# A mixture-of-experts decoder block in float32: the load queue reordered at one expert, the overflow list moved to experts 14 and 15, one load cut to rows and the last one in two

## What was changed

Four edits:

- At the turn the first half of gate/up 21 is issued ahead of the tail of 20, the second half stays behind it (`gu_part`).
- `LIST` is 7 instead of 12: the list's work stands around experts 14 to 16.
- Gate/up 2 comes in eight single k rows of 1.05 MB; each waits for the one k row of expert 0's product that was in its place (`row_used` for even rows, `gu_used` for odd ones), and PE waits for each row in expert 2.
- The last quarter of the tail of 31 (k 6 and 7) comes as two pieces of 524 KB, one for each k, with a semaphore each.

```diff
-LIST = 12
+LIST = 7
...
+            def gu_single_rows(e):
+
+                for j in range(GP):
+                    k = PK * j
+                    sp.wait_ge(row_used, j + 1)
+                    sp.dma_start(gu_ring[:, 1, k, :], gu_v[e, :, F2 * k:F2 * (k + 1)]).then_inc(row_in[j], 16)
+                    sp.wait_ge(gu_used[1], j + 1)
+                    sp.dma_start(gu_ring[:, 1, k + 1, :], gu_v[e, :, F2 * (k + 1):F2 * (k + 2)]).then_inc(gu_in[1][j], 16)
+
+            def gu_part(s, e, done, j):
+
+                sp.wait_ge(gu_used[s], done * 2 + (j + 5))
+                sp.dma_start(gu_half(s, j), gu_half_rows(e, j)).then_inc(guh_in[s][j], 16)
...
-            gu_quarters(1, 2, (1, 2, 3, 4))
+            gu_single_rows(2)
...
             head(TURN * 2, 0, TURN * 2 - 2)
+            gu_part(0, TURN * 2 + 1, TURN - 1, 0)
             tail(TURN * 2, TURN * 2 - 1)
-            gu_load(0, TURN * 2 + 1, TURN - 1)
+            gu_part(0, TURN * 2 + 1, TURN - 1, 1)
             head(TURN * 2 + 1, 1, TURN * 2 - 1)
...
             head(NE - 1, 1, NE - 3)
-            tail_quarters(NE - 1, NE - 2)
+            sp.wait_ge(dn_used, (NE - 2) * 2 + 2)
+            sp.dma_start(quarter_slot(0), quarter_rows(NE - 1, 0)).then_inc(tail_q[0], 16)
+            sp.wait_ge(y_ps, NE - 1)
+            for j in range(2):
+                sp.dma_start(dn_ring[:, 6 + j, :], dn_v[NE - 1, 1, :, D * (2 + j):D * (3 + j)]).then_inc(last_in[j], 16)
...
-                    if not halves and j % PK == 0:
+                    if rows_in and j % PK == 0:
+                        pe.wait_ge(row_in[j // PK], 16)
+                    if not halves and j % PK == (PK - 1 if rows_in else 0):
                         pe.wait_ge(gu_in[s][j // PK], loads * 16)
...
                     if j % freed == freed - 1:
                         ins.then_inc(gu_used[s], 1)
+                    elif rows_out:
+                        ins.then_inc(row_used, 1)
...
-                    if quarters and k in (4, 6):
+                    if last and k >= 6:
+                        pe.wait_ge(last_in[k - 6], 16)
+                    elif quarters and k in (4, 6):
                         pe.wait_ge(tail_q[k // 2 - 2], tails * 16)
...
-            expert(0, 1, 1, None, 1, 1, quarters=True, freed=PK)
+            expert(0, 1, 1, None, 1, 1, quarters=True, freed=PK, rows_out=True)
...
-            expert(2, 1, 2, 1, 2, 3, quarters=True, freed=PK)
+            expert(2, 1, 2, 1, 2, 3, quarters=True, freed=PK, rows_in=True)
...
-            down(NE - 1, 1, NE // 2, FINE + 2, quarters=True)
+            down(NE - 1, 1, NE // 2, FINE + 2, quarters=True, last=True)
```

More of the change, by code:

```diff
@@ L239, in build @@
         gu_used = [sem("gu_used0"), sem("gu_used1")]
+        row_in, row_used = [sem(f"row_in{j}") for j in range(GP)], sem("row_used")
+        last_in = [sem("last_in0"), sem("last_in1")]
         dn_used = sem("dn_used")
@@ L342, in gu_quarters @@
                     sp.dma_start(gu_slot(s, j), gu_rows(e, j)).then_inc(gu_in[s][j], 16)
+            def gu_single_rows(e):
[8 more added lines that the diff above has]
+                sp.dma_start(gu_half(s, j), gu_half_rows(e, j)).then_inc(guh_in[s][j], 16)
             def gu_load(s, e, done):
                 for j in range(2):
-                    sp.wait_ge(gu_used[s], done * 2 + (j + 5))
-                    sp.dma_start(gu_half(s, j), gu_half_rows(e, j)).then_inc(guh_in[s][j], 16)
+                    gu_part(s, e, done, j)
             def head(e, odd, earlier):
@@ L1223, in combine, with gate_up @@
                             ins.then_inc(bd_ps, 1)
-            def gate_up(n, s, loads, before, between=None, halves=False, freed=4):
+            def gate_up(n, s, loads, before, between=None, halves=False, freed=4, rows_out=False, rows_in=False):
                 if before is not None:
@@ L1257, in act_turned, with down @@
                 ins.then_inc(aT_ps, 1)
-            def down(n, odd, heads, tails, quarters=False):
+            def down(n, odd, heads, tails, quarters=False, last=False):
                 pe.wait_ge(aT_ok, n + 1)
```

## The program it belongs to

```
u = rms_norm(h); logits = u @ w_router + b_router; top 4, softmax over them -> gates
for e in 32 experts:
    hgu = tok @ w_gate_up[e] + b_gate_up[e]          # 1024 x 2048
    x_glu = min(hgu[:, 0::2], 7); x_lin = clip(hgu[:, 1::2], -7, 7)
    act = x_glu * sigmoid(1.702 * x_glu) * (x_lin + 1)
    acc += gate[:, e] * (act @ w_down[e] + b_down[e])   # 1024 x 1024
out = rms_norm(h + acc) without the meta tokens
```

## The kernel as it stood

| engine | busy us | share | instructions |
|---|---|---|---|
| PE (matmul) | 985.7 | 95% | 4760 |
| PE weight load | 394.9 | 38% | 4760 |
| DVE | 247.8 | 24% | 661 |
| ACT | 141.2 | 14% | 259 |
| POOL | 24.8 | 2% | 15 |

### One profiled run, no edit

How to read it: one execution, slowest core, us unless ns; L and a number is a source line. 1 busy time by engine, 2 the same in 40 slices (tenths; PEclk the granted TensorE clock), 3 DMA queues, 4 the chain that set the end, 5 groups by cost and what they waited for, 6 DMA issues and landing times.

```text
span 1032.4 us, 11631 instructions
## 1 busy us (share of the span) xinstructions
PE 985.7 (95%) x4760; PEld 394.9 (38%) x4760; DVE 247.8 (24%) x661; ACT 141.2 (14%) x259; POOL 24.8 (2%) x15
## 2 busy tenths in 40 slices
PE   9999999999999999999999999999999999999996
PEld 7888533333333332333333332333333333333332
DVE  6997411111111111011111110111111120111122
ACT  3235311111011110011100100111111100011112
POOL 0260000000000000000000000000000000000000
PEclk9999999999999999999999999999999998999999
DMA  8996799999999999999999999999999999999995
GB/s 245 322 405 262 278 404 427 428 427 433 430 430 427 427 432 434 433 429 430 432 430 425 431 431 437 429 376 429 430 431 435 427 434 429 430 428 428 429 424 210
DMA packets 44288, 419.63 MB, mean 406 GB/s; under 512 B 5980, under 2 KB 22508, under 8 KB 24805
## 3 DMA queue, kind: packets, MB, share of 16 engines
q1 hardware_dynamic: 43524, 418.90, 97.1%
q10 hardware_dynamic: 736, 0.34, 0.1%
HBM read 418.18 MB, written 1.05 MB: 406 GB/s over the span
## 4 chain that ended last, share of the span: by engine, by line
PE 65%; DMA 29%; DVE 2%; ACT 2%; issue 1%; SPq 0%; DVEq 0%; ACTq 0%
DMA dn_ring<-in_w_down 29%; PE bank L1239 27%; PE bank L1271 18%; PE bank L1078 6%; PE bank L1220 4%; PE bank L1195 3%; PE bank L1186 2%; PE bank L1099 1%; ACT reg L605 1%; PE bank L1256 1%; PE bank L1250 1%; PE bank L1034 0%; PE bank L1313 0%; DVE gu_ring L806 0%; PE bank L1151 0%
## 5 line engine op out<-in xcount | busy, mean ns | idle before, releaser
L1239 PE MATMUL bank<-gu_ring,reg 128*64 128x512 f32 x2048 | 447.3, 594 | 0.9 <-DVE reg L898 0.9
L1239 PEld LDWEIGHTS bank<-gu_ring,reg 128*64 128x64 f32 x2048 | 144.2, 137 | 301.0 <-issue 298.2
L1271 PE MATMUL bank<-dn_ring,reg 128*64 128x512 f32 x768 | 172.6, 596 | 25.5 <-DMA dn_ring<-in_w_down 20.9
L932 DVE TENSOR_SCALAR reg<-bank 128x256 f32<-128x256 f32 x64 | 24.2, 419 | 646.9 <-PE bank L1239 646.9
L1271 PEld LDWEIGHTS bank<-dn_ring,reg 128*64 128x64 f32 x768 | 53.7, 137 | 132.9 <-issue 99.9
L600 ACT ACTIVATE reg<-reg 128x512 f32<-128x512 f32 x30 | 18.9, 629 | 463.7 <-DVE reg L932 463.7
L1220 PE MATMUL bank<-reg 64*128 64x512 f32 x256 | 63.6, 615 | 1.0 <-DVE reg L981 0.9
L1271 PE MATMUL bank<-dn_odd,reg 128*64 128x512 f32 x256 | 58.5, 598 | 3.8 <-ACT reg L605 3.8
L1195 PE MATMUL bank<-xh,reg 128*64 128x512 f32 x256 | 60.4, 592 | 0.0
L1078 PE MATMUL bank<-reg,gu_ring 128*128 128x272 f32 (+1 forms) x256 | 58.5, 390 | 0.8 <-DVE reg L720 0.8
L1078 PEld LDWEIGHTS bank<-reg,gu_ring 128*128 128x128 f32 x256 | 48.5, 190 | 9.9 <-issue 0.9
(11 more groups left out here) (216 smaller groups left out, 436.1 us busy)
## 6 DMA issues: line engine op xcount, KB each, us to landing
gu_ring<-in_w_gate_up SPq DMA_DIRECT2D x48, 4096.0 KB, 31.9
dn_ring<-in_w_down SPq DMA_DIRECT2D x40, 2048.0 KB, 25.3
gu_ring<-in_w_gate_up SPq DMA_DIRECT2D x32, 2048.0 KB, 19.4
dn_odd<-in_w_down SPq DMA_DIRECT2D x16, 2048.0 KB, 29.3
dn_ring<-in_w_down SPq DMA_DIRECT2D x16, 1024.0 KB, 11.7
gu_ring<-in_w_in SPq DMA_DIRECT2D x16, 512.0 KB, 7.3
dn_ring<-in_w_out SPq DMA_DIRECT2D x4, 1024.0 KB, 8.3
xh<-in_x SPq DMA_DIRECT2D x2, 512.0 KB, 4.1
```

What stands on the lines that cost most here:

```text
L932: ins = V.tensor_scalar(half(xglu, b), glu_v[:, 0], 7.0, None, ALU.min)
L1239: ins = mm(gub[b][64 * h:64 * h + 64, :], xgT[:, j, :], gu_ring[:, s, j, 1024 * h + 512 * b:1024 * h + 512 * b + 512], start=False, stop=( ...
L1271: ins = mm(db[64 * h:64 * h + 64, :], actT[:, at:at + SLOTS], w[:, k, 512 * h:512 * h + 512], start=(k == 0), stop=(k == KD - 1))
```

## On the chip

The kernel needs nearly the same time, 0.22% less.

The changed kernel takes 1032.23 us (median of 15 runs, 1031.29 to 1035.24) against 1034.5 us (15 runs, 1033.24 to 1037.08): 2.3 us less, ratio 0.9978, 95% interval 0.9971 to 0.9984. A second set of 12 runs gave 1032.55 us, ratio 0.9979 (0.9970 to 0.9988). The prediction was 1031.9 us.

What follows compares the result with a forecast made beforehand. The weight stream bounds the kernel before the turn, PE after it, with 0.8 us margin. Gain 0.8 + 1.6 + 0.2 = 2.6 us: 1031.7 against the profiled execution, 1031.9 against the median; range 1029.2 to 1034.2.

Steps and rivals of the forecast that it cites:

- The turn, 1.6 us: Experts 20/21: queued half of gate/up 21 saves the stream 1.7 us, less 0.1 for the tail of 21: 1.6.
- The list: Experts 14 to 16: 10.8 us of PE work hidden in waits for tails, but for 0.5 us at the turn.
- The margin, 0.8 us: Second half of gate/up 29 lands 0.8 us before PE needs it; an earlier PE gains only that plus the stream's shift.
- Rows, 0.2 us: Gate/up 2 in eight rows: last row lands at 148.8, nothing gained, or at 147.0, 1.8 gained; 0.2 taken.
- Both prices that I weighed: Gate/up 2, a row's time from issue to landing: 6.6 us, like the 1.05 MB quarter, or 4.8 us.
- The last pieces, 0: Last quarter of expert 31's tail in two pieces: worth 0, as the whole quarter is still in time.
- By bytes (1): At the turn, landings follow the mean engine, so the stream gains by bytes: 3.9 us, 1030.4 with rows; chance 0.2.
- Rows (2): Gate/up 2: the rows give their 1.8 us, 4.2 in all, 1030.3; chance 0.1.
- The idle time moves (3): Late PE at expert 19 delays the tail of 21; only 0.8 less 0.5 is earned, 1034.1; chance 0.13.
- Rows that cost (4): Gate/up 2: rows land 3.6 us apart, stream 5.9 us late until the turn, 1038.0; chance 0.05.
- signs of being right: No dip near 686; list between 541 and 580, landing at 654.8 unmoved; PE waits: tails at 14, 19, gate/up to 29.
- signs of being wrong: Dip at 715 to 720; moved tail of 18; PE waiting for head 31 or last pieces; rows over 2.8 us apart.

Runs made afterwards that it cites:

- experiment 1: Kernel before with only the new queue order at the turn; list, gate/up 2 and last quarter as before: 1034.85 us, ratio 0.9998.
- experiment 2: Kernel before with only the list moved to experts 14/15; queue order at the turn as before: 1035.15 us, ratio 1.0004.
- experiment 3: Changed kernel with gate/up 2 back in quarters and the last quarter whole, so turn and list only: 1032.78 us, ratio 0.9987.
- experiment 4: Changed kernel with the last quarter in one piece: 1032.58 us, ratio 0.9981.
- experiment 6: Changed kernel with LIST = 5, the list at experts 10 and 11: 1032.78 us, ratio 0.9984.
- experiment 5: Changed kernel with LIST = 9, the list at experts 18 and 19, right before the turn: 1039.63 us, ratio 1.0053.
- experiment 7: Changed kernel with TURN = 12, the order changing at experts 24/25 instead of 20/21: 1033.05 us, ratio 0.9983.

## Afterwards

### Why the prediction came out as it did

*What bounds the kernel.* Two streams, PE and the weights, with a margin of 0.8 us between them. Experiments 1 to 3 show that they are that close: each edit alone is worth nothing. The 0.8 itself is the reading of one execution (see the margin below).

*The turn, 1.6 us.* The distance from head 20 to head 21 is 29.2 us in the five traces of experiments 1, 3, 4, 6 and after, with the new order, and 30.9 in the two with the old one. The shift is 1.7. The tail of 21 lost nothing: issued 3.1 us before the head of 21 had landed, it came 4.9 behind it (the tail of 20, before, was issued 1.1 us before the head of 20 had landed and came 6.6 behind it). The 0.1 us taken off was not there.

*The list.* The direction held, the size was off. Of 10.8 us before, I expected 10.8 at the new place. The trace of after gives 2.5 behind expert 14 (544.13 to 546.61), 4.7 behind 15 (573.74 to 578.47), and 0.9 + 0.7 in the bias and gate/up of 16: with the 0.4 inside expert 14, 9.2 us. The product with b_down took 1.99 us where it took 3.78, with a granted clock of 1.00 in the stretch 576 to 578 (0.60 from 578 to 580), where before it was 0.57 at 856 to 858 and 0.50 at 858 to 862; both times PE had idled shortly ahead of it. With 1.6 us less to recover, PE was in time at expert 19 already: expert 18 ended 0.5 us late (the chain's 24.81 instead of 25.3) and 19 not at all, where 2.5 and 0.5 were forecast. No cost came of it either way (experiment 6).

*The margin, 0.8 us.* This step missed in part. Second halves of gate/up are in the chain as forecast, at 861.7, 890.96, 920.2 and 949.39. But I wrote that from the late half of 29 on all is PE and no later margin takes its place, and in after the head of 30 does: PE starts down 30 at its landing, 1003.96. That load was not among the margins that I listed. Before, it landed at 958.8 + 45.2 = 1004.0 for a product that started at 1005.20, a margin of 1.2 us, only 0.4 more than at gate/up 29:

```profile
1005.20 6.89 PE bank L1271 x32
...
L353 SPq DMA_DIRECT2D dn_ring<-in_w_down x1: 430/430/430, 958.8 to 958.8; - x1
...
DMA to landing us min/median/max: 45.2/45.2/45.2
```

In after, the stream then lost 0.6 us between the two: the first quarter of gate/up 31 landed 5.5 us behind the one before it (984.2 after 978.7) instead of 4.9. A loss of 0.6 is enough to undo an order that rests on 0.4. Where it comes from stands in the last section. In nine of the eleven traces with the list ahead of the turn a load of w_down behind gate/up 29 is in the chain. The sum: 2.4 was forecast for turn and list, the pair measured 1034.5 x 0.0013 = 1.3 us (0.4 to 2.3) by the medians and 2.3 from the start of gate/up 0 in its one trace; the whole change measured 2.3 (1.7 to 3.0). The size of the 0.8 alone is not shown: experiment 2, where it should stand by itself, has 0.3 in its trace and none in its medians.

*Rows, 0.2 us.* Measured 0.0. Both prices that I weighed have a true half. The first row alone lands 4.8 us after its issue (126.3, 131.1), as in the fast case; but the second, issued at 128.0, lands at 135.4, 4.3 us behind it. Both are there 11.1 us after the start of gate/up 0 (135.4 - 124.30), and the first quarter was there after 10.8 (134.0 - 123.13). The row that starts early does not pull the rest with it.

```profile
L351 SPq DMA_DIRECT2D gu_ring<-in_w_gate_up x1: 328/328/328, 126.3 to 126.3; - x1
...
DMA to landing us min/median/max: 4.8/4.8/4.8
...
L353 SPq DMA_DIRECT2D gu_ring<-in_w_gate_up x1: 328/328/328, 138.3 to 138.3; - x1
...
DMA to landing us min/median/max: 11.9/11.9/11.9
```

The first line is the first row, the second the last one: it lands at 150.2, 25.9 us after the start of gate/up 0, and the last quarter did after 25.5.

*The last pieces, 0.* Right (experiment 4). They landed 1.1 us apart, the second 2.5 us behind the quarter ahead of them; the whole quarter of experiment 4 landed 2.3 us behind it. The Trainium skill, DMA: Bandwidth & Descriptors, section "Anatomy of one DMA", has about 2 us fixed per transfer, fitted there to transfers that GpSimd issues (these are issued by SP); taken in series that would have shown here as some 2 us, and the measurement decides: the second piece cost 0.2 at most.

*The rivals.* By bytes (1): ruled out. The distance of the heads shrank by 1.7 and not 3.2 us, and the dip at 715 to 722 (by bytes (430 - 316) x 7 / 430 = 1.9 us) costs no landing. Rows (2): 0. The idle time moves (3): real as a mechanism, 6.1 us in experiment 5, not reached by the change (its 0.8 less 0.5 gives 1034.2, not 1034.1). Rows that cost (4): no; the eight land 2.4 to 2.5 us apart but for the first two (4.3).

*The signs.* Most of the signs of being right came: no dip near 686, PE waiting for tails at 14 and again at 19, gate/up waits at 26 to 29. Three signs of being wrong came as well, and the runs tell what each is worth. A dip stands at 715 to 722; no landing is late behind it. The first two rows of gate/up 2 land more than 2.8 us apart; the next are in pace. And the tail of 18 lands at 657.2 and not at 654.8: 1.2 us of it is the late start of expert 0, and the rest is less than the 1.5 us that the stream lost at 321; between 555 and 662, where the list is, every landing follows in pace. PE waits for no head of 31 and no last piece in after, but for the head of 30, which no sign named.

### What to carry to other kernels

Where two streams run within a microsecond of each other, look for the margin at every landing before pricing an edit: an edit to one of them is worth at most the margin, and two edits that are each worth nothing may be worth 2 us together. Price a stream by its landings, not by its mean rate; the gap to remove is one after which a landing comes late. And ask of every transfer behind a wait which issue is the next without reserve: work may be moved to where the engine waits anyway only as far ahead of such an issue as it takes to catch up.

### What the runs showed of the hardware

- A dip of the mean rate need not be a loss. 316 GB/s for 7 us at 715 cost nothing, 236 for 7 us at 684 cost 1.7 and not its 3.2. A landing is that of the last of 16 engines, and the others run ahead. The Trainium skill, DMA: Bandwidth & Descriptors, section "Why a DMA increments its semaphore by 16 and not by 1", says that the engines of one transfer finish independently and only the full count means landed; these traces agree. Their semaphore updates, sixteen for each transfer, show how far ahead: before, the engines finished the head of 20 between 685.9 and 688.9 and the tail of 20 between 694.5 and 695.5. Beyond the 4.9 us of the transfer the first of them lost 3.8 us, the mean 3.0, the last 1.7. In after they finished the head of 21 between 716.3 and 720.5 and the tail of 21 between 724.3 and 725.4: the first lost 3.1 us, the mean 1.7, the last nothing. So the bytes give the loss of the mean engine and the landing that of the last one, and an idle queue brings the engines together again.
- With the queue full the stream still loses time now and then, and the traces show where. In before a half landed 11.3 instead of 9.7 us behind its forerunner (745.7), in after another did at 321.3 (11.3). In both, fifteen of the sixteen updates come 9.7 us behind those of the transfer ahead and the last one 11.3: one engine stood still for 1.6 us. 5.7 us before the one landing and 8.1 before the other the profile has a packet of 16 KB on another queue, which it calls q8 instruction (before, window 739.5 to 740.5, and after, 312.5 to 313.5):

```profile
q8 instruction: 1, 0.02, 6.6%
...
q8 instruction: 1, 0.02, 6.7%
```

  There are 20 such packets in each trace, nine or ten of them between 250 and 1012 us. Nearly each of these is followed within 12 us by a transfer whose sixteen updates come 0.1 us late in the mean, which is 1.6 us of one engine. Apart from the tails that are issued late, every landing in that stretch that is more than 0.2 us late is one of these transfers, or follows a packet of 8 KB on the second instruction queue (q14) near 965. Whether the landing moves depends on whether that engine is the last: in after the packet at 978.5 made the first quarter of gate/up 31 0.6 us late, in before the one at 979.7 left it at 4.9. No run changes these packets by themselves, so that they are the cause rests on their positions alone.
- The packets move with the list. With the list at 24/25 four lie between 821 and 901, with it at 14/15 between 545 and 619, with it at 10/11 between 424 and 503. In six of the nine traces with the list at 14/15 a half that landed between 552 and 554 came 10.3 to 11.2 us behind its forerunner, 10.0 in a seventh, with a packet at 546 to 549 each time; in the other two it came in pace. So moving the list also moves the places where the stream can lose; what that is worth no run tells apart. The first quarter of gate/up 31 landed 5.1 to 5.7 us behind its forerunner in all eleven traces with the list ahead of the turn, also in experiment 7, where PE waits for no gate/up, and 4.9 in before and in experiment 1. Together with the start of expert 0, which varies by 2 us, such losses are why single profiles differ from the medians by more than the effect.
